# A one-core decoder step: the opening's loads, layer norm and first transposes laid out anew

## What was changed

The loads of the first constants (`cf`) and the two norm rows are issued by ScalarE instead of SyncE. `x` is standardized by VectorE in one operation (subtract the mean, multiply by the factor) instead of ScalarE. The copies into `xT` are divided anew: ScalarE takes both halves of tile 0 and the second halves of tiles 1 and 2, VectorE the first halves of tiles 1 and 2. `gb` is copied earlier, behind a semaphore of its own. TensorE multiplies a constant `warm` tile into PSUM bank 1 (nothing reads it): 9 times before its wait for the constants, 6 times after the transpose of the norm rows, and 1, 1 and 5 times behind the three tiles' transposes.

```diff
@@ sync @@
-            sp.dma_start(cf[:, 0:CF_FIRST], a["const_f"][:, 0:CF_FIRST]).then_inc(S["ident_in"], 16)
-            for n, v in enumerate(("ln_in_g", "ln_in_b")):
-                sp.dma_start(gb_rows[n * KT:(n + 1) * KT, :], a[v].rearrange("(k p) -> k p", k=KT)).then_inc(S["ident_in"], 16)
@@ tensor @@
-            pe.wait_ge(S["ident_in"], 48)
...
-            nc.tensor.transpose(ps[:, 0, 0:2 * KT], gb_rows[:, :], ident[0:2 * KT, 0:2 * KT])
-            row_stats(1)
+            def keep_warm(n):
+                for _ in range(n):
+                    mm(ps[:, 1, :], warm[:, 0:P], warm[:, :], start=True, stop=True)
+            pe.wait_ge(S["warm_ok"], 1)
+            keep_warm(9)
+            pe.wait_ge(S["ident_in"], 48)
+            nc.tensor.transpose(ps[:, 0, 0:2 * KT], gb_rows[:, :], ident[0:2 * KT, 0:2 * KT]).then_inc(S["gbt_mm"], 1)
+            keep_warm(6)
             for i in range(3):
                 pe.wait_ge(S["x_norm"], i + 1)
                 transpose_x(i, 0, FIRST_BANKS[i], tokens(i))
+                if i == 0:
+                    row_stats(1)
+                keep_warm((1, 1, 5)[i])
             pe.wait_ge(S["xT_ok"], 6)
@@ scalar @@
+            nc.scalar.dma_start(cf[:, 0:CF_FIRST], a["const_f"][:, 0:CF_FIRST]).then_inc(S["ident_in"], 16)
+            for n, v in enumerate(("ln_in_g", "ln_in_b")):
+                nc.scalar.dma_start(gb_rows[n * KT:(n + 1) * KT, :], a[v].rearrange("(k p) -> k p", k=KT)).then_inc(S["ident_in"], 16)
             act.wait_ge(S["setup"], 1)
             f(sums[:, 0:1], eps[:, 0:1], ACT.Sqrt)
-            def standardize(i):
-                act.wait_ge(S["ln_fac"], i + 1)
-                f(tokens(i), tokens(i), ACT.Identity, scale=mv[:, i, 3:4], bias=shift[:, i:i + 1]).then_inc(S["x_norm"], 1)
-            norm_scale(0, 1)
-            standardize(0)
-            norm_scale(1, 2)
-            norm_scale(2, 3)
-            standardize(1)
-            standardize(2)
-            for i in range(3):
-                act.wait_ge(S["xt_mm"], 2 * i + 1)
-                for k, dst, src in first_xT(i, 0):
+            for n in range(3):
+                norm_scale(n, n + 1)
+            act.wait_ge(S["gb_here"], 1)
+            for i, q in ((0, 0), (0, 1), (1, 1), (2, 1)):
+                act.wait_ge(S["xt_mm"], 2 * i + q + 1)
+                for k, dst, src in first_xT(i, q):
                     last = f(dst, src, ACT.Identity, scale=gb[:, k:k + 1], bias=gb[:, KT + k:KT + k + 1])
                 last.then_inc(S["xT_ok"], 1)
@@ vector @@
+            nc.vector.memset(warm[:, :], 1.0).then_inc(S["warm_ok"], 1)
...
-            def factors(i):
+            def half_stats(i, q):
+                step(nc.vector.bn_stats(lns[:, i, q, :], tokens(i)[:, q * 512:(q + 1) * 512]))
+            def standardize(i):
                 dve.wait_ge(S["ln_std"], i + 1)
                 step(nc.vector.reciprocal(mv[:, i, 3:4], mv[:, i, 2:3]))
-                stt(shift[:, i:i + 1], mv[:, i, 0:1], -1.0, mv[:, i, 3:4], ALU.mult, ALU.mult).then_inc(S["ln_fac"], 1)
+                x = tokens(i)
+                ts(x, x, mv[:, i, 0:1], mv[:, i, 3:4], ALU.subtract, ALU.mult).then_inc(S["x_norm"], 1)
+            def first_part(i, q):
+                dve.wait_ge(S["xt_mm"], 2 * i + q + 1)
+                for k, dst, src in first_xT(i, q):
+                    last = ts(dst, src, gb[:, k:k + 1], gb[:, KT + k:KT + k + 1], ALU.mult, ALU.add)
+                last.then_inc(S["xT_ok"], 1)
             dve.wait_ge(S["x_in0"], 16)
-            tile_stats(0)
+            half_stats(0, 0)
+            half_stats(0, 1)
             norm_stats(0, 1)
+            dve.wait_ge(S["x_in1"], 16)
+            half_stats(1, 0)
+            standardize(0)
+            dve.wait_ge(S["gbt_mm"], 1)
+            nc.vector.tensor_copy(gb[:, :], ps[:, 0, 0:2 * KT]).then_inc(S["gb_here"], 1)
+            half_stats(1, 1)
+            norm_stats(1, 2)
             dve.wait_ge(S["x_in2"], 64)
             tile_stats(2)
             dve.wait_ge(S["ident_in"], 48)
             spread_stats()
-            factors(0)
-            dve.wait_ge(S["x_in1"], 16)
-            tile_stats(1)
-            norm_stats(1, 2)
+            standardize(1)
             norm_stats(2, 3)
-            step(nc.vector.tensor_copy(gb[:, :], ps[:, 0, 0:2 * KT]))
-            factors(1)
-            factors(2)
-            for i in range(3):
-                dve.wait_ge(S["xt_mm"], 2 * i + 2)
-                for k, dst, src in first_xT(i, 1):
-                    last = ts(dst, src, gb[:, k:k + 1], gb[:, KT + k:KT + k + 1], ALU.mult, ALU.add)
-                last.then_inc(S["xT_ok"], 1)
+            standardize(2)
+            dve.wait_ge(S["gb_here"], 1)
+            first_part(1, 0)
+            first_part(2, 0)
```

More of the change, by code:

```diff
@@ L178, in trunk_step @@
         lns = sb("lns", [P, 3, 2, 6])
-        gb_rows, gb, shift = sb("gb_rows", [2 * KT, P]), sb("gb", [P, 2 * KT]), sb("shift", [P, 4])
+        gb_rows, gb = sb("gb_rows", [2 * KT, P]), sb("gb", [P, 2 * KT])
         mv = sb("mv", [P, 3, 4])
@@ L264, in trunk_step @@
         assert place["C0"][1] - place["C0"][0] >= 8 * D and place["T2"][1] - place["T1"][0] >= 8 * D
+        warm = over("warm", [P, 512], "G", 0, "G", BF16)
         x1, x1q = over("x1", [P, 2, D], "G", 20480, "EM"), over("x1q", [P, QW], "G", 28672, "EM")
```

## The program it belongs to

```python
def _layernorm(x, g, b):
    mu = jnp.mean(xf, axis=-1, keepdims=True)
    var = jnp.mean(jnp.square(xf - mu), axis=-1, keepdims=True)
    return (xf - mu) * lax.rsqrt(var + LN_EPS) * g + b
...
def trunk(x, p, C_in, n_in, m_in, S_in):
    x = _layernorm(x, ln_in_g, ln_in_b)
    mix, C, n, m, S = _mixer(x, ...)      # x @ w_in (1024 x 3592), mLSTM and HGRN2 heads, @ w_out
    x = _layernorm(DEEPNORM_ALPHA * x + mix, ln1_g, ln1_b)
    ple = sigmoid(x @ w_ple_gate) * (p @ w_ple_proj)
    ffn = _moe(x, ...)                    # top 4 of 32 experts, each 3 matrices 1024 x 1024
    x = _layernorm(DEEPNORM_ALPHA * x + ffn + ple, ln2_g, ln2_b)
```

## The kernel as it stood

| | |
|---|---|
| time, median of 3 | 1200.2 us |
| span of the profiled execution | 1199.7 us |
| TensorE matmul busy | 1128.7 us (94%) |
| VectorE / ScalarE / GpSimd busy | 401.0 / 208.3 / 57.2 us |
| HBM over the span | 368 GB/s; about 428 GB/s from 270 us on |
| DMA share from 8 us to 35 us | 1.01 to 1.10 of the 16 engines |
| mean granted TensorE clock, whole span | 0.987 |
| granted clock in 0 to 60 us / 60 to 80 us / 80 to 100 us | 1.00 / 0.92 / 1.00 |
| chain that ended last, whole span | PE 62%, DMA 26%, DVE 7% |

### Its profile

One profiled execution on the slowest core, in us unless ns is written; L12 is line 12 of the kernel. 1 busy time (PEld: TensorE's weight loads), 2 busy tenths in 40 slices (PEclk: granted clock), 3 DMA queues, 4 the chain that ended last, 5 costly groups with the idle time before them and its releaser, 6 DMA issues.

```text
span 1199.7 us, 13344 instructions
## 1 busy us (share of the span) xinstructions
PE 1128.7 (94%) x5741; PEld 476.1 (40%) x5756; DVE 401.0 (33%) x626; ACT 208.3 (17%) x390; POOL 57.2 (5%) x69
## 2 busy tenths in 40 slices
PE   6899999999999999999999999999999999999996
PEld 5677775644333332333333333333333333232331
DVE  6976445642222123222222222222222322212213
ACT  4345332511010110010101010101010101020011
POOL 2200241200000000000000000000000000000000
PEclk9999999999999999999999999999999999999998
DMA  9652227699999999999999999999999999999994
GB/s 318 209 178 70 71 75 249 273 361 414 428 429 428 428 429 428 428 428 429 413 430 428 429 426 430 427 429 426 428 423 430 421 430 426 428 428 428 411 423 155
DMA packets 44636, 442.20 MB, mean 369 GB/s; under 512 B 5104, under 2 KB 5536, under 8 KB 18464
## 3 DMA queue, kind: packets, MB, share of 16 engines
q1 hardware_dynamic: 39712, 425.67, 85.0%
q0 software_dynamic: 4864, 15.64, 4.1%
HBM read 436.56 MB, written 4.73 MB: 368 GB/s over the span
## 4 chain that ended last, share of the span: by engine, by line
PE 62%; DMA 26%; DVE 7%; issue 1%; ACT 1%; SPq 1%; POOL 1%; DVEq 0%
PE ps L1240 39%; DMA four<-in_w_up 20%; PE ps L734 6%; DMA four<-in_w_gate 5%; PE ps L1125 3%; PE ps L1007 2%; DVE y_s L2271 2%; PE ps L1180 1%; PE ps L1216 1%; PE ps L762 1%; PE ps L1283 1%; DVE h_s L2267 1%; DMA V<-in_p_sample 1%; PE ps L1129 1%; PE ps L1234 1%
## 5 line engine op out<-in xcount | busy, mean ns | idle before, releaser
L1240 PE MATMUL ps<-ring,hTe 128*64 128x512 f32 x688 | 207.0, 599 | 5.1 <-issue 5.1
L1240 PE MATMUL ps<-four,xTe 128*64 128x512 f32 x608 | 181.4, 611 | 10.2 <-DMA four<-in_w_up 10.2
L1240 PE MATMUL ps<-ring,xTe 128*64 128x512 f32 x400 | 128.9, 598 | 1.4 <-DMA four<-in_w_gate 1.4
L734 PE MATMUL ps<-xT,ring 128*128 128x288 f32 x448 | 117.7, 420 | 5.0 <-ACT rows L1447 2.4
L1240 PE MATMUL ps<-four,xTe1b 128*64 128x512 f32 x352 | 112.5, 600 | 8.7 <-DMA four<-in_w_up 8.7
L1240 PEld LDWEIGHTS ps<-ring,hTe 128*64 128x64 f32 x688 | 59.1, 136 | 122.5 <-issue 122.0
L1240 PE MATMUL ps<-four,hTe 128*64 128x512 f32 x256 | 106.6, 599 | 0.0
L734 PEld LDWEIGHTS ps<-xT,ring 128*128 128x128 f32 x448 | 86.1, 196 | 31.2 <-issue 3.0
L2267 DVE TENSOR_SCALAR h_s<-ps 128x512 f32<-128x512 f32 x32 | 21.8, 683 | 193.5 <-PE ps L1240 193.5
L1240 PEld LDWEIGHTS ps<-four,xTe 128*64 128x64 f32 x608 | 51.2, 139 | 79.6 <-issue 79.4
L2239 DVE TENSOR_TENSOR xs<-xs,ps 128x512 f32<-128x512 f32 x56 | 38.5, 687 | 117.6 <-PE ps L1216 117.6
(11 more groups left out here) (446 smaller groups left out, 1087.5 us busy)
## 6 DMA issues: line engine op xcount, KB each, us to landing
four<-in_w_gate SPq DMA_DIRECT2D x44, 2048.0 KB, 17.6
ring<-in_w_down SPq DMA_DIRECT2D x41, 2048.0 KB, 15.8
four<-in_w_up SPq DMA_DIRECT2D x33, 2048.0 KB, 15.9
ring<-in_w_up SPq DMA_DIRECT2D x31, 2048.0 KB, 15.1
ring<-in_w_gate SPq DMA_DIRECT2D x18, 2048.0 KB, 12.6
four<-in_w_down SPq DMA_DIRECT2D x13, 2048.0 KB, 18.0
ring<-in_w_in SPq DMA_DIRECT2D x28, 512.0 KB, 5.7
ring<-in_w_down SPq DMA_DIRECT2D x10, 1024.0 KB, 16.3
```

The lines of the kernel that those rows point to most:

```text
L734: last = mm(ps[:, bank, 0:NT], w, xT[:, k, :], start=k == 0, stop=k == KT - 1)
L1240: last = mm(ps[64 * q:64 * q + 64, bank0 + half, :], lhs(k, q), weights(stage, k, q)[:, half * 512:(half + 1) * 512], start=w == 2 and k = ...
```

## Expected

The opening was taken as bound by GpSimd's early loads and VectorE's chain behind them, not TensorE's first matmul. Sooner loads 2.2 us plus a shorter stop 0.7 us gave 1200.2 - 2.9 = 1197.3 us, range 1194.8 to 1199.8.

## Timing with the edit

About level: a run takes 0.25% more time than it did.

The changed kernel takes 1202.28 us, median of 20 runs (1201.03 to 1204.55), the kernel before in its 20 runs beside it 1200.17 us. The medians differ by 2.1 us. The ratio is 1.0025, 95% interval 1.0018 to 1.0032, which is slower by 2.2 to 3.8 us; 1197.3 was forecast, and the time lies outside the range.

A forecast was written before the change was run, and what follows sets the result against it.

The forecast's parts named there:

- The sum: Whole kernel: 2.2 us from sooner loads plus 0.7 us from a shorter TensorE stop, 2.9 us faster.
- the gain of the opening: Opening: norm rows issued sooner and a shorter TensorE stop together save 2.9 us.
- GpSimd's loads and VectorE's chain behind them bound the opening: Opening: waits lead from ScalarE through VectorE to GpSimd's last early load at 24.27 us; TensorE's first matmul does not bound.
- TensorE's slack ahead of the stop near 59 us: TensorE stands still 2.4 us for ScalarE's copy of a projection; 1.5 us from faster first matmuls falls into this slack.
- the norm rows land sooner: Opening: rows issued about 2.8 us sooner from ScalarE's empty queue; 2.2 us passed on through GpSimd, its loads and VectorE.
- that sharing: Opening: x loads share the DMA engines with the norm rows, losing some of the 2.8 us and leaving 2.2 us.
- the first projection stays near 16 us: Opening: ScalarE's 16 copies, about 5.3 us, begin behind its third square root at 10.8 us, so the start hardly moves.
- a shorter stop near 59 us: Behind TensorE's stop, 16 matmuls at lowered clock took 5.84 us against 4.08; 1.8 us may be saved, 0.7 us counted.
- 2.9 us are carried to the end: From opening to kernel end: the whole gain persists, as the projections' progress starts the experts' loads.
- The strongest way to slower: Opening: first matmul past 17 us, clock drops in gaps, loads no sooner, 1.8 us slow stretch: 1202.0 us; slower 0.08.

## Review

### Why the prediction was wrong

The main cause of the outcome isn't in the opening. The change also dropped the 128 x 4 tile `shift` from the list of SBUF tiles, a line that the excerpt of the diff doesn't show. That moved four of the eight places that the experts' weights land in by 32 bytes, from multiples of 64 to odd multiples of 32, counted from the first tile; loads into them are slightly slower, and the experts' stage, about 950 us long, runs at the pace of that stream. This is shown from both sides: with the tile reserved again the changed kernel took 1198.77 us (0.9998 of the kernel before, 0.9985 to 1.0011), and with the tile moved behind the others, and nothing else, the kernel before took 1202.34 us (1.0023, 1.0011 to 1.0034), in agreement with the changed kernel's own ratio of 1.0025.

Two steps of the prediction failed. The sum put the tile list at nothing, without a word on it, and it was worth about 2.8 us to slower. And the gain of the opening, put at 2.9 us, was mis-sized: with the tile back the new opening measured between 1.8 us faster and 1.3 us slower.

Point by point:

- That GpSimd's loads and VectorE's chain behind them bound the opening, with TensorE's slack ahead of the stop near 59 us: borne out. The chain still begins on the last of these loads. The first 16 projection matmuls became 1.4 us faster (4.18 against 5.57 us), and 2.6 us slower than that with the matmuls on the constant left out (6.8 us), and the stop, TensorE's wait for ScalarE near 58 us, was there each time, 2.4 and 1.1 us long.
- That the norm rows land sooner, worth 2.2 us: mis-sized, it was 0.6 us. They were issued 2.65 us sooner (1.74 against 4.39 us), but let GpSimd start at 7.11 instead of 7.73 us. The row's load took 5.1 us from issue to landing instead of 3.0. The x tile was ready at 4.81 us instead of 4.36, and at 4.34 us with the changed kernel's rows issued by SyncE again: which fits that the small loads and the x loads held each other up on the DMA engines they share. The prediction named that sharing and took 0.6 us for it instead of about 2.
- That the first projection stays near 16 us, behind ScalarE's 16 copies: right to 0.7 us. The 16 copies took 5.35 us (5.3 forecast) and began at 11.29 us (10.8 forecast).
- That a shorter stop near 59 us may save 1.8 us of half clock, counted as 0.7: in the changed kernel's profile it saved nothing, with the wait at 2.4 us and the 16 matmuls behind it at 5.84 us, as before. The mechanism is seen in other runs: behind waits of 1.1 us, with the rows by SyncE again and with the constant matmuls left out, the 16 matmuls took 4.15 us. The size can't be put down to the change: the kernel before with nothing but its places moved had a wait of 1.9 us and 4.15 us behind it, and the changed kernel with the tile back one of 2.0 us and 5.84.
- That 2.9 us are carried to the end: not borne out. Even with the tile back the interval ends at 1.8 us faster. Whether the 0.7 us by which the opening led at 58 us reach the end is below what these runs resolve. The wait near 980 us shows how a lead of TensorE can be lost: the changed kernel came 1.7 us sooner, both got their weights at 979.6 us, so it waited 2.49 us instead of 0.81, and the clock fell behind the longer wait (0.88 against 1.00 in that stretch), so 16 matmuls took 5.35 us instead of 3.65. These two kernels differ in their places too, so how much of that longer wait is the lead and how much the slower stream isn't shown.
- The strongest way to slower was put at 1202.0 us, close to the 1202.28 measured, but by another road: a late first matmul, loads no sooner, a slow stretch at the stop. With the tile back the same opening costs nothing measurable, so that the number came near is luck.

Size of the main cause: the mean 16 KB packet took about 1.1 ns longer with the moved places (618.9 to 619.2 against 617.8 to 618.2 ns in four traces each). With 23088 packets over 16 engines that makes 1443 x 1.1 ns = 1.6 us. Measured are about 2.8 us (0.0023 of 1200). The rest would fit the longer waits for weights and the clock behind them, as in all four kernels with moved places there was a stretch at 0.88 with a group of 16 matmuls of 5.35 us near 980 us, and in none of the other four; this share wasn't isolated. By the Trainium skill, page "TensorE: Matmul & The Clock Gate", section "Part 1: The HAM clock gate", the gate follows how busy TensorE has been recently; the traces agree in kind: near 980 us the clock held behind a wait of 0.8 us, fell behind 2.5 us, and did either behind 2.0 to 2.1 us; near 379 us a wait of 2.5 us left it at full speed in the kernel before, so the length of one wait alone doesn't decide it.

Why an offset of 32 bytes costs 3 ns in 611 isn't settled. That it is the offset of the place is borne out inside each kernel: of the packets whose place can be worked out, 7% took 614 ns or more in one of the two moved 16 KB places of the kernel before and 78% in the changed kernel, 24% and 82% in the other, while a third such place, which stands at an odd multiple of 32 in both, had 76% and 81%.

What the new opening is worth by itself: nothing that these runs can measure, 0.9998 with an interval of 0.0013 to either side. The start of the second tile's statistics near 217 us lay at 217.7, 218.5, 215.5 and 214.5 us in the four profiles with the old opening and its near relatives and at 215.3, 216.4, 215.0 and 215.0 us in those with the new one, so it moves between profiles of nearly the same opening by more than the 0.7 us in question.

### What to carry to other kernels

Read a diff for what it does to addresses, not only to instructions: a tile added or dropped ahead of the buffers of a DMA-bound stream moves all of them, and here 32 bytes outweighed all else in the change. In this kernel the stream ran at 428 to 429 GB/s in most slices with the places as they were and at 427 with four of them 32 bytes lower. Before an opening is blamed or praised, put the layout back (reserve the dropped bytes) and measure again. And in a kernel whose long stage waits for one stream, microseconds saved ahead of it count only if the stream itself starts sooner and keeps its rate.

### What the runs showed of the hardware

- A 16 KB packet took 611 ns in the median, and 614 ns with four of the eight places for the experts' weights moved from multiples of 64 bytes to odd multiples of 32, counted from the first tile; a fifth stood at such a multiple in both. 8 KB packets went from 309 to 312 ns in the same kernels.
- Issuing small loads from an empty queue moved their issue by 2.65 us and their landing by 0.6 us, while the x tile beside them was ready 0.45 us later: what held them was past the issuing queue, which fits the DMA engines that both use.
- Use of ScalarE's queue for three loads had no price of microseconds: time minus span was 1.99 to 2.10 us in the kernels where ScalarE issued them and 1.83 to 1.90 us in the others, among them the one in which it issued a single row; that is 0.1 to 0.3 us.
